# Two raw value chunks, wide value products and halo logits in column groups in a hybrid decoder layer

## The diff under test

Chunk 1's values join chunk 0's in being made from raw x and weights. The other chunks' values of the first branch, and six chunks of the second branch's, are made 512 columns at a time instead of twice 256. Chunks are normed in the order 2, 3, 0, 4, 1, 5, 6, 7, the first loads and all steps of the start are reordered, chunks 5, 6 and 7 of x take other buffers, and they are loaded ahead of most weight tiles. The halo's logits are made in plain float32, each head in its own 32 output rows (a column group of TensorE), in place of a three-part product with padded queries; the sum over the two softmaxes moves into the product that turns them (`pick`). In differential attention the transposes stand two steps later.

```diff
-OWN_FIRST, OWN_BETWEEN = 3, 4
-X_SLOT = (0, 1, 2, 3, 4, 1, 0, 2)
-NORMS = (1, 2, 3, 0, 4, 5, 6, 7)
+RAW_CHUNKS = 2
+OWN_FIRST, OWN_BETWEEN = 4, 3
+X_SLOT = (0, 1, 2, 3, 4, 2, 3, 0)
+NORMS = (2, 3, 0, 4, 1, 5, 6, 7)
...
+def value_order(b):
+
+    if b == HG:
+        return [(half, i) for i in range(NT) for half in ((LEFT, RIGHT) if i < RAW_CHUNKS else (BOTH,))]
+    if b == DA:
+        return [(half, i) for half in (LEFT, RIGHT) for i in range(NT)]
+    return [(LEFT, i) for i in range(2)] + [(BOTH, i) for i in range(2, NT)] + [(RIGHT, i) for i in range(2)]
+
+
+def value_cols(half):
+    return slice(0, 4 * P) if half == BOTH else slice(2 * P * half, 2 * P * (half + 1))
...
+            add("V", (HG, half, q), ("in", W_IN["hv"] + 2 * (half == RIGHT)), KT if q >= RAW_CHUNKS else 2 * KT)
...
+    def wide(steps):
+
+        return [(at if at <= 16 else 16 + (at - 16) // 2 if at <= 112 else at - 48, step) for at, step in steps]
+
+    values = lambda b: parts_of(*[("V", (b, half, i)) for half, i in value_order(b)])
     state["split"] = SLOTS
-    order.extend([("sq", 0), ("xw", 0), ("add", 0), ("hi", 0), ("lo", 0), ("sq", 1), ("add", 1), ("xw", 1), ("hi", 1)])
+    order.extend([("sq", 0), ("xw", 0), ("add", 0), ("hi", 0), ("lo", 0), ("hi", 1), ("lo", 1), ("sq", 1), ("add", 1), ("xw", 1)])
     leaving = []
     for q in range(CHUNKS):
-        blocks = [parts_of(("V", (HG, half, q))) for half in range(2)] + [parts_of((kind, (HG, u))) for kind, u in own_after(q)]
+        chunk = [half for half, i in value_order(HG) if i == q]
+        blocks = [parts_of(("V", (HG, half, q))) for half in chunk] + [parts_of((kind, (HG, u))) for kind, u in own_after(q)]
         evacs = [step for parts in blocks for steps in parts for step in steps if step[0] == "evac"]
         blocks = [[[step for step in steps if step[0] != "evac"] for steps in parts] for parts in blocks]
+        at = lambda n, *steps: [(n, step) for step in steps]
         if q == 0:
-            run(blocks[0], [(8, ("column",)), (8, ("sum", 0))] + [(13, step) for step in (
-                ("sum", 1), ("root", 1), ("column_root",), ("root", 0), ("y", 1), ("lo", 1), ("norm", 1), ("own", 1), ("hi", 2), ("sq", 2),
-                ("lo", 2), ("hi", 3), ("add", 2), ("xw", 2), ("lo", 3), ("sq", 3))])
-            run(blocks[1])
+            run(blocks[0], at(8, ("column", 0), ("sum", 0)))
+            run(blocks[1], at(0, ("column_root", 0), ("root", 0), ("hi", 2), ("lo", 2), ("hi", 3), ("lo", 3), ("sq", 2), ("add", 2), ("xw", 2))
+                + at(8, ("column", 1), ("sum", 1), ("column_root", 1), ("root", 1), ("sq", 3)))
         elif q == 1:
-            run(blocks[0], [(4, ("sum", 2)), (4, ("root", 2)), (4, ("y", 2)), (4, ("norm", 2))])
-            order.extend([("add", 3), ("xw", 3)] + leaving + [("sq", 4)])
-            run(blocks[1], [(5, ("sum", 3)), (5, ("root", 3)), (5, ("y", 3)), (5, ("norm", 3)), (5, ("add", 4))])
+            run(blocks[0], at(10, ("sum", 2), ("root", 2), ("y", 2), ("add", 3), ("norm", 2)))
+            order.extend(leaving + [("xw", 3)])
+            run(blocks[1], at(12, ("sum", 3), ("root", 3), ("y", 3), ("sq", 4)))
+        elif q == 2:
+            run(blocks[0], at(0, ("y", 0), ("norm", 3), *leaving, ("norm", 0), ("own", 0), ("add", 4), ("xw", 4), ("sq", 5)))
         else:
-            if q + 2 < CHUNKS:
-                order.append(("xw", q + 2))
-            if q == 2:
-                order.extend([("y", 0), ("norm", 0), ("own", 0)])
-            elif q + 1 < CHUNKS:
-                order.extend([("root", q + 1), ("y", q + 1), ("norm", q + 1)])
-            order.extend(leaving)
-            if q + 3 < CHUNKS:
-                order.extend([("sq", q + 3), ("add", q + 3)])
-            run(blocks[0], [(4, ("rows",))] * (q == ROWS_AT))
-            run(blocks[1], [(6, ("sum", q + 2))] * (q + 2 < CHUNKS))
-            if q == CHUNKS - 1:
-                order.extend(evacs[:2])
-                for parts, step in zip(blocks[2:], evacs[2:]):
-                    run(parts)
-                    order.append(step)
-                break
-            for parts in blocks[2:]:
+            steps = [("sum", q + 1), ("root", q + 1), ("y", q + 1)] if q + 1 < CHUNKS else []
+            steps += [("y", 1)] if q == 3 else []
+            steps += [("norm", q + 1)] if q + 1 < CHUNKS else []
+            steps += [("norm", 1), ("own", 1)] if q == 3 else []
+            steps += [("add", q + 2), ("xw", q + 2)] if q + 2 < CHUNKS else []
+            steps += [("sq", q + 3)] if q + 3 < CHUNKS else []
+            run(blocks[0], at(0, *leaving) + at(4 if q == 4 else 2, *steps) + at(6, ("rows",)) * (q == ROWS_AT))
+        if q == CHUNKS - 1:
+            order.extend(evacs[:1])
+            for parts, step in zip(blocks[1:], evacs[1:]):
+                run(parts)
+                order.append(step)
+            break
+        if q >= RAW_CHUNKS:
+            for parts in blocks[1:]:
                 run(parts)
         leaving = evacs
     order.append(("wait_start",))
...
+    run(values(SB), wide(
...
+    run(values(DA), [(7 + 4 * j, ("sb", NT * 3 + j)) for j in range(NT + SB_TAIL)])
...
-          (6, ("da_logits", 0, 1)), (4, ("da_exp", 0)), (6, ("da_halo", 1)), (10, ("da_comb", 0)), (3, ("da_halo_put",)),
-          (12, ("da_turn", 0))]
+          (6, ("da_logits", 0, 1)), (4, ("da_exp", 0)), (6, ("da_halo", 1)), (10, ("da_comb", 0)), (18, ("da_turn", 0))]
     for u in range(1, HEADS):
-        da += [(7, ("da_logits", u, 0)), (5, ("da_logits", u, 1)), (5, ("da_exp", u)), (6, ("da_pv", u - 1)),
-               (10, ("da_comb", u)), (12, ("da_turn", u))]
+        da += [(6, ("da_logits", u, 0)), (5, ("da_logits", u, 1)), (5, ("da_exp", u)), (6, ("da_pv", u - 1)),
+               (9, ("da_comb", u)), (14, ("da_turn", u))]
     da[-1] = (14, da[-1][1])
...
-        last = max(last, at, step_at["norm", 1] if n == SLOTS else 0)
+        last = max(last, at, step_at["norm", 2] if n == SLOTS else step_at["norm", 0] if n == SLOTS + OWN_BETWEEN else 0)
...
-        hq = sb(region_a, "da_hq", [P, HEADS, 2, P], F32R)
+        hq = sb(region_a, "da_hq", [P, HEADS, HALO_ROWS])
...
             load_x(0)
-            sp.dma_start(small[:, 0:2 * KT + 6], dram["small"]).then_inc(s["const_in"], 16)
+            sp.dma_start(small[:, 0:2 * KT + 14], dram["small"]).then_inc(s["const_in"], 16)
             load_unit(0)
+            load_unit(1)
             load_x(1)
-            for n in range(1, SLOTS):
-                load_unit(n)
+            load_unit(2)
+            load_unit(3)
...
+                        act.activation(v_plain[:, i, 0, cols], ps_g, ACT.Identity, scale=column[:, i:i + 1]).then_inc(s["values_out"], 1)
...
-                unit, k = GROUPS[g][2] + part // KT, part % KT
+                unit, k, q = GROUPS[g][2] + part // KT, part % KT, GROUPS[g][1][2]
                 if k == 0:
                     raw_loaded(pe, unit)
-                    pe.wait_ge(s["xw_ok"], 1)
+                    pe.wait_ge(s["xw_ok"], q + 1)
                 cols = slice(P * (part // KT), P * (part // KT + 1))
-                return pe.matmul(bank(g % BANKS)[:, cols], x_of(0)[:, k], raw_of(unit)[:, k], start=k == 0, stop=k == KT - 1,
+                return pe.matmul(bank(g % BANKS)[:, cols], x_of(q)[:, k], raw_of(unit)[:, k], start=k == 0, stop=k == KT - 1,
...
+                    tiles = 4 if half == BOTH else 2
+                    w_hi, w_lo = (W[:, slot:slot + tiles, w, part] for w in range(2))
+                    mm = product(pe, ps_g[:, 0:tiles * P], hT[:, part, 0, rows], hT[:, part, 1, rows], w_hi, w_lo, first, last)
...
-                        for u in range(HEADS):
-                            mm = product(pe, T0[:, cols], hq[:, u, 0], hq[:, u, 1], keys(u)[:, 0, cols], keys(u)[:, 1, cols],
-                                         u == 0, u == HEADS - 1)
+                        for part in range(2):
+                            for u in range(HEADS):
+                                rows = slice(HALO_ROWS * u, HALO_ROWS * (u + 1))
+                                mm = pe.matmul(T0[rows, cols], hq[:, u], f32(keys(u)[:, part, cols]), start=part == 0, stop=part == 1,
+                                               skip_group_check=True)
...
-                        mm = pe.transpose(bank(7)[:, 16 * i:16 * (i + 1)], lgh[:, P * i:P * (i + 1)], ident[0:16, 0:16])
+                        mm = pe.matmul(bank(7)[:, 8 * i:8 * (i + 1)], lgh[:, P * i:P * (i + 1)], pick, start=True, stop=True,
+                                       skip_group_check=True)
```

More of the change, by code:

```diff
@@ L34 @@
 HALO = 2
+HALO_ROWS = 32
 NQ = P + HALO
@@ L68 @@
 HG, SB, DA = range(3)
+LEFT, RIGHT, BOTH = range(3)
 W_IN = {"hq": 0, "hf": 4, "hv": 8, "hg": 12, "sq": 16, "sk": 20, "sv": 24, "dq": 28, "dk": 32, "dv": 36, "gate": 40}
@@ L128, in make_groups @@
     add = lambda kind, args, unit, parts=KT: groups.append((kind, args, AT[unit], parts))
```

(142 more changed lines are left out.)

31 lines of the change are left out of this document (13 added, 18 removed).

## The program it belongs to

```python
h = rmsnorm(x, attn_norm_w)
hq, hf, hi, hg, sq, sk, sv, dq, dk, dv, gates = split(h @ w_in)
y_a = hgrn2(hq, hf, hi, hg) @ w_hgrn_out             # gated linear recurrence, 4 heads
y_b = stick_breaking(sq, sk, sv) @ w_sb_out          # 8 heads of 64
y_c = diff_attention(dq, dk, dv, lam, rel_bias) @ w_diff_out  # softmax - lam * softmax, 4 heads
x = x + (sigmoid(g_a) * y_a + sigmoid(g_b) * y_b + sigmoid(g_c) * y_c) @ w_out
x = x + conv_glu_ffn(rmsnorm(x, ffn_norm_w))         # 1024 -> 2 * 2816 -> 1024
out = rmsnorm(x, final_norm_w)
```

## The kernel as it stood

| | |
|---|---|
| time, median of 3 runs | 630.68 us (630.23 to 631.27) |
| the profiled execution | 629.95 us |
| its span on the slowest core | 628.2 us |
| TensorE products busy | 600.8 us, 96% |
| TensorE weight loads busy | 552.7 us |
| VectorE, ScalarE, GpSimd busy | 278.3, 231.3, 191.7 us |
| HBM read | 88.24 MB |
| TensorE's wait for the first weights | 8.2 us |

### Profiler output for the unedited kernel

How to read it: one execution, slowest core, us unless ns; L and a number is a source line. 1 busy time by engine, 2 the same in 40 slices (tenths; PEclk the granted TensorE clock), 3 DMA queues, 4 the chain that set the end, 5 groups by cost and what they waited for, 6 DMA issues and landing times.

```text
span 628.2 us, 10896 instructions; the slowest of 8 cores (624.1 to 628.2 us)
## 1 busy us (share of the span) xinstructions
PE 600.8 (96%) x4318; PEld 552.7 (88%) x4318; DVE 278.3 (44%) x574; ACT 231.3 (37%) x507; POOL 191.7 (31%) x186
## 2 busy tenths in 40 slices
PE   4789999999999999999999999999999999999996
PEld 4789897889999888989999888988899999999995
DVE  3866304445483167777600011155442225444544
ACT  3643223444222155665611111121523134544445
POOL 0000082222040578667640400121100211445542
PEclk9999999999999999999999999999999999999999
DMA  8862237001010131021011321898779999999000
GB/s 256 224 249 68 69 103 232 34 34 34 1 67 2 73 135 34 34 67 35 2 34 34 101 101 67 213 339 236 202 232 328 326 319 345 342 316 344 29 1 35
DMA packets 25730, 89.49 MB, mean 142 GB/s; under 512 B 2968, under 2 KB 3992, under 8 KB 25680
## 3 DMA queue, kind: packets, MB, share of 16 engines
q1 hardware_dynamic: 25680, 88.80, 44.4%
HBM read 88.24 MB, written 0.54 MB: 141 GB/s over the span
## 4 chain that ended last, share of the span: by engine, by line
PE 81%; DVE 9%; DMA 3%; ACT 3%; issue 2%; SPq 0%; ACTq 0%; DVEq 0%
PE ps L1483 26%; PE ps L431 15%; PE ps L433 15%; PE ps L432 15%; DMA conv<-in_conv 2%; PE ps L1588 1%; PE ps L1742 1%; DMA raw<-in_weights 1%; PE ps L1598 1%; PE ps L1663 1%; DVE xr L1392 1%; PE ps L1763 1%; PE ps L1492 1%; DVE xr L1367 1%; DVE sb_w L1321 1%
## 5 line engine op out<-in xcount | busy, mean ns | idle before, releaser
L431 PE MATMUL ps<-W,hT 128*128 128x256 f32 x368 | 106.5, 289 | 4.2 <-ACT v_plain L867 3.7
L433 PE MATMUL ps<-W,hT 128*128 128x256 f32 x368 | 103.8, 282 | 0.0
L432 PE MATMUL ps<-W,hT 128*128 128x256 f32 x368 | 103.6, 282 | 0.0
L766 POOL TENSOR_SCALAR W<-raw 128x1024 fp32r<-128x1024 f32 x20 | 21.2, 1061 | 188.3 <-PE ps L433 188.3
L431 PE MATMUL ps<-hT,W 128*128 128x512 f32 x192 | 77.0, 401 | 0.0
L433 PE MATMUL ps<-hT,W 128*128 128x512 f32 x192 | 76.1, 396 | 0.0
L432 PE MATMUL ps<-hT,W 128*128 128x512 f32 x192 | 76.0, 396 | 0.0
L431 PEld LDWEIGHTS ps<-W,hT 128*128 128x128 f32 x368 | 69.5, 189 | 6.0 <-ACT v_plain L867 4.2
L432 PEld LDWEIGHTS ps<-W,hT 128*128 128x128 f32 x368 | 69.4, 189 | 0.4 <-issue 0.2
L433 PEld LDWEIGHTS ps<-W,hT 128*128 128x128 f32 x368 | 69.0, 188 | 0.0
L1483 PEld LDWEIGHTS ps<-h_own,raw 128*128 128x128 f32 x480 | 56.2, 190 | 2.7 <-issue 2.3
(11 more groups left out here) (270 smaller groups left out, 1211.4 us busy)
## 6 DMA issues: line engine op xcount, KB each, us to landing
raw<-in_weights SPq DMA_DIRECT2D x82, 512.0 KB, 8.0
raw_w<-in_weights SPq DMA_DIRECT2D x35, 512.0 KB, 13.7
raw_k<-in_weights SPq DMA_DIRECT2D x23, 512.0 KB, 15.4
xr<-in_x SPq DMA_DIRECT2D x8, 512.0 KB, 10.5
raw_a<-in_weights SPq DMA_DIRECT2D x8, 512.0 KB, 16.7
da_bias<-bias_rows SPq DMA_DIRECT2D x4, 448.0 KB, 9.6
raw_v<-in_weights SPq DMA_DIRECT2D x2, 512.0 KB, 16.4
sb_mask_raw<-in_sb_masks SPq DMA_DIRECT2D x1, 580.0 KB, 5.9
```

Source lines behind the costliest of these rows:

```text
L431: eng.matmul(out, a_hi, b_hi, start=start, stop=False, skip_group_check=True)
L432: eng.matmul(out, a_hi, b_lo, start=False, stop=False, skip_group_check=True)
L433: return eng.matmul(out, a_lo, b_hi, start=False, stop=stop, skip_group_check=True)
L766: return pool.tensor_scalar(out_ap, in_ap, 1.0, 0.0, ALU.mult, ALU.add)
```

## On the chip

New time over old: 0.9866, so faster.

The changed kernel takes 622.45 us where the kernel before takes 630.97 (medians of four executions each): a ratio of 0.9866, 95% interval 0.9844 to 0.9888, or 8.5 us less. In some executions of every kernel here one die runs at a lower granted clock; they count in these two medians, but in no ratio and no other time of this document, and without them the two kernels take 622.19 (621.95 to 622.70) and 630.68 us.

What follows compares the result with a forecast made beforehand. The prediction took TensorE to bound the kernel nearly everywhere, so only columns streamed and idle stretches count. Its sum: 630.7 - 10 - 0.5 - 1 - 1 = about 618.5 us, range 613 to 626.

Steps and rivals of the forecast that it cites:

- the starved TensorE: Start stage: TensorE starves behind VectorE, busy 6.80 of 10 and 12.21 of 15 us, as chunk 1 needs norm and splits.
- 10 + 0.5 + 1 + 1: Forecast savings in us: start stage 10, wider value products 0.5, halo logits 1, later transposes 1.
- The raw chunk: Start stage: chunk 1 raw costs TensorE 7.2 us instead of 5.7, but fills it while VectorE prepares chunk 2.
- the start's gain: Start stage, ending at 88.06 us before: about 10 us gained, carried to the end because TensorE is busy behind it.
- the count of TensorE's work in the stage: Start stage without waits: 14.3 + 33.8 + 14.3 + 3.6 = 66 us, so it could end at 74 to 75 us.
- remaining waits: Start stage: 2 to 4 us of TensorE waits expected to stay after the change.
- Wide products: Value products: two narrow ones cost what one wide one does, so widening saves under 1 us.
- Halo logits: Halo: 24 wide products, 5.6 us, become 32 plain-float ones taking 3.5 to 6 us if groups overlap; worth 0 to 2.
- column groups one after another: Halo logits: 13.8 us, 8 us more; with only 6 us gained at the start, ends at 632 us; slower 0.08.
- Later transposes: Differential attention: moving the transposes later saves about 1 us of waits.

## Afterwards

### Why the prediction was right, and where it was not

**The main cause: TensorE no longer runs dry in the start stage.** From its first product to the first product of the forget gates TensorE was busy 72.43 us before and 72.41 after, but it idled 7.18 us before and idles 0.30 us after. With a first product 0.55 us earlier, the stage's end moved from 87.81 to 80.36 us: 7.45 of the 7.6 us by which the profiled span shrank. Everything behind it kept its length within 0.2 us as a whole. The prediction had put the gain there, named the starved TensorE as its reason and forecast 618.5 us (613 to 626); measured were 622.45. Its terms, 10 + 0.5 + 1 + 1, add up to 618.2.

**The reason given for the starving was too narrow.** The prediction said that TensorE starves because chunk 1 needs its norm and the weights' splits before its values. TensorE's waits for these two were 0.3 and 0.2 us in the kernel before. The long ones came later: 3.0 us for the sums of squares of chunks 2 and 3, and 3.7 us for ScalarE to empty PSUM, of which 2.8 us behind the norm of chunk 0. The first fits the prediction's picture of an overloaded VectorE, the second is a matter of order.

**The raw chunk was needed, but is not the whole cause.** The prediction said that chunk 1's raw products, though longer on TensorE, fill it while VectorE prepares chunk 2. With chunk 1 split again and put behind chunk 4, all else as changed, the kernel took 626.6 us, 4.4 us more: TensorE then has no product with the weights from 21.16 to 25.64 us and runs the next ones at 1.2 GHz. But it was still 0.57% (3.6 us) faster than before. In that run, too, the 3.7 us of waiting for PSUM are gone, and the new order empties PSUM ahead of chunk 0's norm; so the order of steps is the likely source of the rest. No run took it back alone, so this isn't shown.

**The loads were missed as a condition.** The change holds most weight tiles back behind the last chunks of x, and the prediction gave this no weight. With the old order of loads back, the changed kernel took 630.9 to 631.8 us, as long as before: chunk 6 of x then queues behind nine weight tiles, lands 16.93 us after its issue, and TensorE stands still from 47.3 to 55.1 us. In the new schedule the chunk is wanted 8.0 us after its issue, before it was 18.0 us. So the raw chunk and the hold are not two gains to be added; each closes a hole in the same stage, and with either open half or all of the gain is lost. That the forecast held without a word on the loads was in part luck.

**The size of the start's gain was put too high by 2.5 us.** The term that was mis-sized is the count of TensorE's work in the stage, 66 us; it was busy 72.4 us, before and after. The count left out what both kernels do: the first 16 raw instructions take 3.76 us instead of 1.8, the six products that make the rows of the bias take 2.24 us, the columns of squares about 1 us; the rest are small differences. So what the prediction took for idle time was partly work: only 7.18 us were idle before, and 10 could not be won. The expected 2 to 4 us of remaining waits were too many (0.30 us came), which made up for a part of the missing work: 7.45 us came instead of 10.

**Wide products, right.** The prediction gave them under 1 us because pace goes by columns (0.119 us for 256, 0.233 for 512). With every wide product issued as two the kernel took 623.7 us, 1.5 us more, and the intervals of the two kernels overlap.

**Halo logits, right in mechanism and size.** The 24 wide products of before took 5.58 us; the 32 float32 ones in four column groups take 3.57. Put into one group, 32 of them take 13.8 us, so what the prediction feared most, column groups one after another, was a real price that was not paid. Of the 2.0 us, 1.1 go back to the products that turn the halo's weights (0.59 us before, 1.69 after), so 0.9 us remain where 1 was forecast; from the product for the biases to the end the kernel became 0.5 us shorter. The Trainium skill, "TensorE: Matmul & The Clock Gate", under "Measured speedup vs the span model", has column groups run at once too, with 2.38 times the speed for three; here four give 13.8 / 3.57 = 3.9 times.

**Later transposes, wrong.** They were to save 1 us of waits; TensorE waited 1.8 us for them before and 1.9 after, so standing two steps later took nothing off the wait.

### What to carry to other kernels

When TensorE waits at the start for another engine to prepare its data, a form of the same product that needs less preparation can pay even if it costs TensorE more (7.2 us instead of 5.7 here), but only if the next data arrive as much sooner: look at what the DMA queue holds ahead of them. Undoing parts one at a time does not split such a gain into shares; it shows what each is a condition for. Count all of TensorE's instructions in the stage, small ones too, before calling a gap idle.

### What the runs showed of the hardware

In the run with chunk 1 split again TensorE began no product between 21.2 and 24.31 us, then ran four small ones. Its granted clock was 1.00 up to 24 us and 0.50 (1.2 GHz) from 25 us on, and 512-column products came every 0.43 us instead of 0.233, until about 2.7 us into the next burst. In the run with the old loads the clock was 0.50 behind 7.8 us without work too, and the slow pace lasted 5 us into the next burst. In the kernel before, a wait of 2.5 us (26.5 to 29.0 us) left the clock at 1.00 on core 5, the slowest. But on core 0 the same wait stood from 24.8 to 27.2 us, and the clock fell behind it:

```profile
28.40:31.60 3.20, 3.20 (x17) 3.20 (x17) 1.78 (x2) 1.32 (x2) 0.00 (x0) 0.51 1.02 307
```

From 20 to 60 us the mean granted clock was 0.96 on seven of the eight cores before, and it is 1.00 on all eight after. So a wait can cost more than its own length: in the run with the old loads 7.8 us of waiting cost the stage 9.4 us on the same core (its end moved from 80.68 to 90.06 us). The Trainium skill, "TensorE: Matmul & The Clock Gate", under "What's actually happening", says that the clock halves after idle time; these traces agree (1.00 to 0.50).

Order among column groups hardly mattered: head by head or group by group, the 32 instructions took 3.61 and 3.57 us. If each had to wait for the one ahead of it in the program to start, the four of a head would stand 0.43 us apart and head by head would take about 11 us (an estimate). So products of a free group start ahead of earlier ones that wait for theirs. In the run with 32 added products in one group, records of products that come later in the program stand ahead of that group's last one, which fits.
